# A dense half step's down projection by seven quarter products in sequence, with the sums of its weights formed and stored during the gate and up products

## The chip, the cores and the metric

The kernel runs on one core of a Trainium2 chip. The metric is the time of one execution on the device in microseconds (us), as the median of several runs; less is better. Times without a unit below are microseconds.

## What is computed

One layer of a decoder for 1024 prompt tokens and 8 x 8 sample tokens, 1088 in all, with a model width of 1024. It has a dense half step, a mixer (sparse attention and a gated delta rule) and a second dense half step. The change is in the two half steps:

```python
def swiglu(x, w_gate, w_up, w_down):
    return (jax.nn.silu(x @ w_gate) * (x @ w_up)) @ w_down

def ffn_half_step(x, w_gate, w_up, w_down, g, b):
    return layer_norm(DEEP_ALPHA * x + 0.5 * swiglu(x, w_gate, w_up, w_down), g, b)
...
        xp = ffn_half_step(xp, ffn1_w_gate[l], ffn1_w_up[l], ffn1_w_down[l], ln1_g[l], ln1_b[l])
...
        xp = mixer_residual(xp, att, gdn, w_o[l], ln2_g[l], ln2_b[l])
...
        xp = ffn_half_step(xp, ffn2_w_gate[l], ffn2_w_up[l], ffn2_w_down[l], ln3_g[l], ln3_b[l])
```

`w_gate` and `w_up` are 1024 x 2816, `w_down` is 2816 x 1024, everything in float32.

## The kernel before

Both half steps are `ffn_two` (L189), called at L3789 and L3892. It has two parts, and each engine's list of work is written out by hand in a block of its own; engines meet at counting semaphores only, and each works through its list in order.

**Precision.** A float32 operand is split into a high part, rounded on the scalar engine (ACT), and a low part, the rest, made on the vector engine (DVE). A product is then three matmuls: high by high, high by low, low by high. Weights pass through a ring of five places, `w_hi` and `w_lo`.

**Part one, gate and up products.** 22 phases (`phase` on ACT and DVE), an even one for gate, the next one for up, each pair for 256 of the 2816 hidden columns. In a phase, eight quarter products are replaced by seven (a scheme of Strassen and Winograd): the input's seven forms (`home_form_hi`, `home_form_lo`) stay on chip, the weights' four sums are made by `mix` (L793 to L804). A product is 24 matmuls of 272 columns (`product`, L438), so a phase has 168. The seven products use four pairs of banks in the order 0, 1, 2, 0, 1, 2, 3; the vector engine and the scalar engine empty them (`first_p`, `sum_v`, `third_p`, `sum_w`; L638, L644 and L877 to L909). The fourth product needs pair 0 again, which the scalar's copy L638 frees, and the fifth needs pair 1, which the vector's first add, L877, frees. After an up phase the vector multiplies silu(gate) by up (L918), and SP stores the result h in memory (L322).

Beside the phases the scalar engine sums rows of 1024 weights (`row_sum`, L611), for the means that the layer norm takes off: 22 jobs "d" of `w_down`, and in the first half 8 jobs "o" of the mixer's output weights ahead of them. GpSimd (POOL) loads each job's rows into one buffer, `raw_row`, once the sum before is done (L377). `row_jobs` sets how many jobs a phase has: in the first half two in each of phases 0 to 8 and one after that; in the second half one, but two in phase 20. A phase's first job is summed after the high part of the next phase's first weight, a second one at the end of the scalar's phase (in phase 20 ahead of the next weights). In phases 6 to 12 the vector adds a residual row (`sum_stream`, L857).

**Part two, down product.** 132 units (`half_unit`, L471): three slices of 364 tokens, by two halves of the outputs, by 22 blocks of 128 hidden rows. A unit is 12 matmuls of 364 columns into four banks, while the other four are emptied (`add`, L931). GpSimd loads h back slice by slice (`split_load`, L364) through two buffers, ACT and DVE split it (L624, L847) into `home_splits`, and weights come on SP's queue (L294), 256 KB a unit. The layer norm of a slice runs beside the next slice; the last one's is the tail. In the last phase of part one the first five splits stand between the adds of `phase`.

## Time and profile before

| what | us |
|---|---|
| median of 3 runs | 2907.86 (2907.15 to 2910.32) |
| profiled execution | 2915.13 |
| its span, first to last instruction | 2913.5 |
| TensorE (PE) busy | 2652.0 |
| vector engine (DVE) busy | 1861.4 |
| scalar engine (ACT) busy | 1239.0 |
| part one of the first half ends, of the second | 523.9, 2627.7 |
| part two of the first half ends, of the second | 794, 2897 |

Busy time of an engine is the time in which it has an instruction at work; matmuls are pipelined, so the mean duration of one is longer than the step from one to the next. An idle engine shows what ended its wait in brackets, as [4.53 <-ACT first_res L638]. PEclk is the granted clock of TensorE, 1.00 for 2.4 GHz and 0.50 for 1.2.

### The profile page before, as it was taken

The numbers are of one execution on the slowest core, as the hardware profiler recorded it, in microseconds if no ns is written. First come the engines' busy times: TensorE is split into PE (matmuls) and PEld (weight loads), VectorE is DVE, ScalarE is ACT, GpSimd is POOL, SyncE is SP. The second block draws the span as 40 slices with busy tenths as digits, with TensorE's granted clock in tenths as the row PEclk, the third lists the DMA queues.
The fourth block names the chain that finished last, engine by engine and source line by source line (L and its number), as shares of the span: only waits on it lengthen the run. The fifth ranks groups of instructions, "written<-read, shape, count | busy, mean of one in ns | idle before, by whom it ended". The sixth has DMA issues, their size and how long they took to land. (4 is left out here: it accounts for less than half of the span.)

```text
span 2913.5 us, 48333 instructions
## 1 busy us (share of the span) xinstructions
PE 2652.0 (91%) x18334; PEld 2433.5 (84%) x18334; DVE 1861.4 (64%) x3154; ACT 1239.0 (43%) x2142; POOL 299.7 (10%) x509
## 2 busy tenths in 40 slices
PE   5999999999989999968788788697959999999998
PEld 5999999999988799844588655366959999999998
DVE  6656666656465678738777578554476666666664
ACT  3433333545333557812355544353143333334553
POOL 0000000101000000006000000473000000001000
PEclk7999999999989999958899899899969999999999
DMA  5344333766341122225110200586123333237653
GB/s 183 118 145 151 106 101 100 224 205 187 91 120 43 45 75 75 82 90 117 44 40 23 60 16 23 148 246 203 30 90 108 122 128 118 81 113 264 197 190 110
DMA packets 279406, 336.04 MB, mean 115 GB/s; under 512 B 61265, under 2 KB 200865, under 8 KB 279176
## 3 DMA queue, kind: packets, MB, share of 16 engines
q1 hardware_dynamic: 211656, 206.29, 23.1%
q0 software_dynamic: 36832, 115.39, 12.0%
q10 hardware_dynamic: 30688, 11.27, 1.5%
q8 instruction: 147, 2.41, 0.3%
q14 instruction: 83, 0.68, 0.1%
HBM read 273.21 MB, written 59.64 MB: 114 GB/s over the span
## 5 line engine op out<-in xcount | busy, mean ns | idle before, releaser
L438 PE MATMUL ffn_ps<-home_form_hi,ffn_w_hi 128*128 128x272 f32 x2464 | 516.9, 291 | 54.4 <-DVE home_form_lo L834 44.6
L471 PE MATMUL ffn_ps<-home_splits,ffn_w_hi 128*128 128x364 f32 (+1 forms) x2112 | 522.7, 329 | 0.6 <-DVE home_splits L847 0.6
L438 PE MATMUL ffn_ps<-home_form_hi,ffn_w_lo 128*128 128x272 f32 x2464 | 514.8, 291 | 0.0
L438 PE MATMUL ffn_ps<-home_form_lo,ffn_w_hi 128*128 128x272 f32 x2464 | 513.4, 290 | 0.0
L438 PEld LDWEIGHTS ffn_ps<-home_form_hi,ffn_w_hi 128*128 128x128 f32 x2464 | 393.2, 191 | 56.5 <-issue 54.5
L438 PEld LDWEIGHTS ffn_ps<-home_form_lo,ffn_w_hi 128*128 128x128 f32 x2464 | 392.8, 191 | 0.0
L438 PEld LDWEIGHTS ffn_ps<-home_form_hi,ffn_w_lo 128*128 128x128 f32 x2464 | 389.8, 191 | 0.0
L471 PEld LDWEIGHTS ffn_ps<-home_splits,ffn_w_hi 128*128 128x128 f32 x2112 | 373.6, 188 | 0.8 <-issue 0.8
L471 PE MATMUL ffn_ps<-home_splits,ffn_w_lo 128*128 128x364 f32 (+1 forms) x1056 | 346.9, 329 | 0.0
L471 PEld LDWEIGHTS ffn_ps<-home_splits,ffn_w_lo 128*128 128x128 f32 x1056 | 198.9, 188 | 0.0
L828 DVE SCALAR_TENSOR_TENSOR ffn_w_lo<-first_ffn_raw_g,ffn_row_mean,ffn_w_hi 128x512 fp32r<-128x512 f32 x132 | 98.5, 751 | 112.1 <-ACT ffn_w_hi L587 112.1
L828 DVE SCALAR_TENSOR_TENSOR ffn_w_lo<-second_ffn_raw_g,ffn_row_mean,ffn_w_hi 128x512 fp32r<-128x512 f32 x132 | 98.1, 750 | 101.0 <-ACT ffn_w_hi L587 100.5
L587 ACT ACTIVATE ffn_w_hi<-first_ffn_raw_g,ffn_row_mean 128x512 fp32r<-128x512 f32 x132 | 95.1, 723 | 138.1 <-PE ffn_ps L471 108.4
L587 ACT ACTIVATE ffn_w_hi<-second_ffn_raw_g,ffn_row_mean 128x512 fp32r<-128x512 f32 x132 | 94.7, 721 | 124.7 <-PE ffn_ps L471 93.3
L578 ACT ACTIVATE ffn_w_hi<-ffn_w_lo_plain 128x512 fp32r<-128x512 f32 x88 | 55.4, 630 | 177.3 <-DVE ffn_w_lo_plain L802 163.4
L820 DVE TENSOR_TENSOR ffn_w_lo<-ffn_w_lo_plain,ffn_w_hi 128x512 fp32r<-128x512 f32 x88 | 60.9, 692 | 85.2 <-ACT ffn_w_hi L578 85.2
L2726 ACT ACTIVATE first_res<-main_scores_p,main_top_cand 128x768 bf16<-128x768 f32 (+2 forms) x96 | 99.0, 1034 | 33.2 <-DVE main_top_cand L2713 33.2
L377 POOL DMA_DIRECT2D ffn_raw_h<-in_ffn_w_down x44 | 23.3, 530 | 751.1 <-ACT ffn_raw_h L611 639.7
L93 PE MATMUL proj_ps_a<-first_x_hi,proj_w_hi 128*128 128x364 f32 x336 | 81.6, 353 | 15.5 <-DVE proj_w_lo L1517 14.0
L93 PEld LDWEIGHTS proj_ps_a<-first_x_hi,proj_w_hi 128*128 128x128 f32 x336 | 59.9, 199 | 27.8 <-issue 18.2
L578 ACT ACTIVATE ffn_w_hi<-ffn_w_two 128x512 fp32r<-128x512 f32 x44 | 27.8, 632 | 128.6 <-DVE ffn_w_two L796 128.6
L364 POOL DMA_DIRECT2D ffn_raw_h<-scratch_h x66 | 47.6, 721 | 333.5 <-DVE home_splits L847 291.7
(684 smaller groups left out, 5240.9 us busy)
## 6 DMA issues: line engine op xcount, KB each, us to landing
first_ffn_raw_g<-in_ffn_w_down SPq DMA_DIRECT2D x132, 256.0 KB, 3.0
second_ffn_raw_g<-in_ffn_w_down SPq DMA_DIRECT2D x132, 256.0 KB, 3.4
ffn_raw_h<-in_ffn_w_down POOLq DMA_DIRECT2D x44, 512.0 KB, 4.0
ffn_raw_h<-scratch_h POOLq DMA_DIRECT2D x44, 364.0 KB, 4.7
scratch_h<-first_res SPq DMA_DIRECT2D x22, 544.0 KB
scratch_h<-second_res SPq DMA_DIRECT2D x22, 544.0 KB, 4.5
first_ffn_raw_g<-in_ffn_w_gate SPq DMA_DIRECT2D x11, 1024.0 KB, 7.1
first_ffn_raw_u<-in_ffn_w_up SPq DMA_DIRECT2D x11, 1024.0 KB, 5.5
```

What stands on the lines that cost most here:

```text
L93: last = pe.matmul(out[:, s, 0:USED[s]], w(k), x(k)[:, s * SL:s * SL + USED[s]], start=start and n == 0 and p == 0, stop=stop and n == len ...
L364: pool.dma_start(raw_h[:, g % 2, :, 0:w], h_d[2 * c:2 * c + 2, :, sl * SL:sl * SL + w].rearrange("f p c -> p f c")).then_inc(s[f"h_in{g % ...
L377: pool.dma_start(raw_row, w_down[0, bass.ts(row, P), :]).then_inc(s["row_in"], 16)
L438: last = pe.matmul(ps[:, 2 * b + a, 0:QT], w[:, n % RING, k * P:(k + 1) * P], forms[i][x][:, k, a * QT:(a + 1) * QT], start=k == 0 and p = ...
L471: last = pe.matmul(ps[:, bank, 0:w], wt[:, unit % RING, a * P:(a + 1) * P], splits[:, h, x, 0:w], start=k == 0 and i == 0, stop=k == FB - ...
L578: act.activation(four(w_hi[:, n % RING, :]), src, ACT.Copy).then_inc(whi_done, 1)
L587: act.activation(w_hi[:, unit % RING, :], raw_half[:, n % 4, :], ACT.Identity, bias=row_mean[:, k:k + 1]).then_inc(whi_done, 1)
L820: dve.tensor_tensor(four(w_lo[:, n % RING, :]), src, four(w_hi[:, n % RING, :]).bitcast(F32), ALU.subtract).then_inc(wlo_done, 1)
L828: dve.scalar_tensor_tensor(w_lo[:, unit % RING, :], raw_half[:, n % 4, :], row_mean[:, k:k + 1], w_hi[:, unit % RING, :].bitcast(F32), ALU ...
L2726: act.activation(self.part(dump, i), self.score(i), ACT.Sign, bias=self.candidate(i), accum_out=self.count[:, i:i + 1]).then_inc(act_count ...
```

## The change

Part two becomes seven products of quarters as in part one. h is cut into four quarters (even and odd blocks of hidden rows, first and second half of the tokens), `w_down` into four (even and odd blocks, first and second half of the outputs). Each product sums over 11 blocks, for 512 outputs and 544 tokens, into all eight banks at once; products 0 to 5 follow each other, the seventh goes in two passes of half the outputs. All outputs stay on chip and are put together as products end.

- The four sums of h quarters are made by the vector engine after each multiply (`form_h`), and SP stores seven forms for each pair of phases instead of two blocks.
- The four sums of weight quarters are made by the vector engine in part one (`form_w`), out of the rows that the scalar engine sums. A job "w" is half of the columns of two blocks, so 22 jobs as before, of 512 KB in two loads; GpSimd stores the four sums (`scratch_w`) before it loads the next rows. A job's forms stand behind the low part of weight 3 of the next phase for a phase's first job, and at the start of the next phase for a second one.
- A row sum is two instructions of 512 columns, joined later (`join_means`). The second job of phase 20 is summed at the end of that phase, as all second ones are.
- The residual sum stands behind the low parts at the start of a phase instead of at the end of the one before, with one buffer instead of two.
- Part two has 88 units, the last 22 of half size. Eight splits of 544 columns stand in the last phase; later ones use four buffers.
- The layer norm runs on halves of the tokens: the second half of the tokens beside the last pass, the first half in the tail. The mixer reads its input in two pieces of 544 instead of three of 364, and the padding columns are set to 0.

```diff
 def row_jobs(first):
 
     jobs = [("o", k) for k in range(KT)] if first else []
-    jobs += [("d", k) for k in range(FB)]
+    jobs += [("w", b) for b in range(FB)]
...
+UNITS_OF = [(i, c, (0, 1, 2, 3)) for i in range(6) for c in range(PAIRS)]
+UNITS_OF += [(6, c, ms) for ms in ((0, 1), (2, 3)) for c in range(PAIRS)]
+AHEAD = 8
+SPLIT_ORDER = list(range(10)) + [11, 12, 13, 10] + list(range(14, 7 * PAIRS))
...
                 sp.wait_ge(s["multiplied"], j + 1)
-                for f in range(2):
-                    sp.dma_start(h_d[2 * j + f].rearrange("p (t c) -> p t c", t=2), gate[:, 2 * f:2 * f + 2, :]
-                                 ).then_inc(s["h_out"], 16)
+                for i, f in ((0, 0), (3, 2), (5, 3)):
+                    sp.dma_start(h_d[i, j], gate[:, f, :]).then_inc(s["h_out"], 16)
+                for n, (i, src) in enumerate(((4, turned_h[0]), (2, gate[:, 1, :]), (1, turned_h[1]),
+                                              (6, turned_h[2]))):
+                    sp.wait_ge(s["h_mixed"], 4 * j + n + 1)
+                    sp.dma_start(h_d[i, j], src).then_inc(s["h_out"], 16)
...
                 if b >= 1:
                     pool.wait_ge(s["row_summed"], b)
-                if kind == "d":
-                    pool.dma_start(raw_row, w_down[0, bass.ts(row, P), :]).then_inc(s["row_in"], 16)
+                if b >= 1 and jobs[b - 1][0] == "w":
+                    last = jobs[b - 1][1]
+                    pool.wait_ge(s["w_formed"], 4 * last + 4)
+                    pool.dma_start(ws_d[:, last // 2, :, (last % 2) * 256:(last % 2 + 1) * 256].rearrange(
+                        "f p c -> p f c"), w_forms).then_inc(s["w_stored"], 16)
+                if kind == "w":
+                    for j in range(2):
+                        pool.dma_start(chunk[:, j], w_down[0, bass.ts(row // 2 * 2 + j, P), :].rearrange(
+                            "p (i c) -> p i c", i=2)[:, :, (row % 2) * 256:(row % 2 + 1) * 256]
+                                       ).then_inc(s["row_in"], 16)
...
+            def down_unit(n):
+                i, c, ms = UNITS_OF[n]
+                unit = UNITS + n
+                pe.wait_ge(wlo_done, unit + 1)
+                pe.wait_ge(s["split"], SPLIT_ORDER.index(PAIRS * i + c) + 1)
+                h = PAIRS * (i % 2) + c
+                for at, m in enumerate(ms):
+                    if c == 0 and i == 0:
+                        pe.wait_ge(summed, 7 * PHASES - 7 + (3, 4, 6, 7)[m])
+                    elif c == 0:
+                        pe.wait_ge(s["added"], 4 * (i - 1) + m + 1)
+                        if m == 2 and i == 6:
+                            pe.wait_ge(s["rooted"], 1)
+                    for p, (w, x) in enumerate(((w_hi, 0), (w_hi, 1), (w_lo, 0))):
+                        for a in range(2):
+                            last = pe.matmul(ps[:, 2 * m + a, 0:QT], w[:, unit % RING, at * P:(at + 1) * P],
+                                             splits[:, h, x, a * QT:(a + 1) * QT],
+                                             start=c == 0 and p == 0, stop=c == PAIRS - 1 and p == 2)
...
+                for j in range(2):
+                    part = raw_row[:, j * 512:(j + 1) * 512]
+                    at = k // 2 * 2 + j
+                    ins = act.activation(part, part, ACT.Identity, accum_out=row_part[:, k % 2, at:at + 1])
+                ins.then_inc(s["row_summed"], 1)
...
+            def form_w(b):
+                kind, k = jobs[b]
+                if kind == "o":
+                    return
+                dve.wait_ge(s["row_summed"], b + 1)
...
+                    dve.wait_ge(s["w_stored"], 16 * k)
+                a11, a21, a12, a22 = chunk[:, 0, 0], chunk[:, 0, 1], chunk[:, 1, 0], chunk[:, 1, 1]
+                dve.tensor_tensor(w_forms[:, 0], a21, a22, ALU.add).then_inc(s["w_formed"], 1)
+                dve.wait_ge(s["w_formed"], 4 * k + 1)
+                dve.tensor_tensor(w_forms[:, 1], w_forms[:, 0], a11, ALU.subtract).then_inc(s["w_formed"], 1)
+                dve.tensor_tensor(w_forms[:, 2], a11, a21, ALU.subtract).then_inc(s["w_formed"], 1)
+                dve.wait_ge(s["w_formed"], 4 * k + 2)
+                dve.tensor_tensor(w_forms[:, 3], a12, w_forms[:, 1], ALU.subtract).then_inc(s["w_formed"], 1)
+
+            def form_h(j):
+                dve.wait_ge(s["multiplied"], j + 1)
...
+                dve.tensor_tensor(turned_h[0], g3, g1, ALU.subtract).then_inc(s["h_mixed"], 1)
...
+                dve.tensor_tensor(turned_h[2], g2, turned_h[1], ALU.subtract).then_inc(s["h_mixed"], 1)
...
             def phase(q):
                 upper, j = q % 2 == 1, q // 2
+                if not upper and q:
+                    form_h(j - 1)
...
+                if 6 <= q < 13:
+                    sum_stream(q - 5)
+                for b in jobs_of[q - 1][1:] if q else ():
+                    form_w(b)
+                if q == PHASES - 1:
+                    join_means()
```

How the lists move, at three places. The first is GpSimd's list in part one of the first half, from the last four jobs "o" on. `ffn_raw_h` is the one buffer for rows, `first_res<-scratch_x` a residual row, `scratch_w` the store of the forms. Before:

```order
L380 DMA ffn_raw_h<-in_w_o 128x1024 [waits ffn1_row_summed] x4
L377 DMA ffn_raw_h<-in_ffn_w_down 128x1024 [waits ffn1_row_summed]
L389 DMA first_res<-scratch_x 128x1088 [waits ffn1_x_made,ffn1_x_out1,ffn1_x_out0]
L377 DMA ffn_raw_h<-in_ffn_w_down 128x1024 [waits ffn1_row_summed] x2
L389 DMA first_res<-scratch_x 128x1088
```

With the change:

```order
L431 DMA ffn_raw_h<-in_w_o 128x1024 [waits ffn1_row_summed] x4
L426 DMA ffn_raw_h<-in_ffn_w_down 128x2x256 [waits ffn1_row_summed]
L426 DMA ffn_raw_h<-in_ffn_w_down 128x2x256
L440 DMA first_res<-scratch_x 128x1088 [waits ffn1_x_made,ffn1_x_out1,ffn1_x_out0]
L422 DMA scratch_w<-first_res 128x4x256 [waits ffn1_w_formed,ffn1_row_summed]
L426 DMA ffn_raw_h<-in_ffn_w_down 128x2x256 x2
```

From the second job "w" on, a store that waits for the forms stands ahead of every load.

The second place is the vector's list at the start of phase 6 of the first half, from the multiply to the add of product 1. Before:

```order
L918 TENSOR_TENSOR first_res<-first_res 128x4x544 [waits ffn1_summed,ffn1_silu_done]
L857 TENSOR_TENSOR first_res<-first_res 128x1088 [waits ffn1_residual_summed,ffn1_x_in0]
L804 TENSOR_TENSOR ffn_w_lo_plain<-first_ffn_raw_g,ffn_w_two 128x512 [waits tables_in]
L820 TENSOR_TENSOR ffn_w_lo<-ffn_w_lo_plain,ffn_w_hi 128x512 [waits ffn1_whi_done]
L820 TENSOR_TENSOR ffn_w_lo<-first_ffn_raw_g,ffn_w_hi 128x512 [waits ffn1_whi_done]
L877 TENSOR_TENSOR first_res<-first_res,ffn_ps 128x544 [waits ffn1_multiplied,tables_in,ffn1_copied]
```

With the change, behind the multiply (L1035 now):

```order
L925 TENSOR_TENSOR home_plain<-first_res 128x544 [waits ffn1_h_out,ffn1_multiplied]
L927 TENSOR_TENSOR first_res<-first_res 128x544 [waits ffn1_h_mixed]
L929 TENSOR_TENSOR home_plain<-first_res 128x544 [waits ffn1_h_mixed]
L931 TENSOR_TENSOR first_res<-first_res,home_plain 128x544 [waits ffn1_h_mixed]
L868 TENSOR_TENSOR ffn_w_lo_plain<-first_ffn_raw_g,ffn_w_two 128x512 [waits tables_in]
L884 TENSOR_TENSOR ffn_w_lo<-ffn_w_lo_plain,ffn_w_hi 128x512 [waits ffn1_whi_done]
L884 TENSOR_TENSOR ffn_w_lo<-first_ffn_raw_g,ffn_w_hi 128x512 [waits ffn1_whi_done]
L965 TENSOR_TENSOR first_res<-first_res 128x1088 [waits ffn1_residual_summed,ffn1_x_in]
L913 TENSOR_TENSOR first_res<-ffn_raw_h 128x256 [waits ffn1_w_stored,ffn1_row_summed]
L915 TENSOR_TENSOR first_res<-first_res,ffn_raw_h 128x256 [waits ffn1_w_formed]
L916 TENSOR_TENSOR first_res<-ffn_raw_h 128x256
L918 TENSOR_TENSOR first_res<-ffn_raw_h,first_res 128x256 [waits ffn1_w_formed]
```

Four operations of `form_h` and, where the phase before has a second weight job, four of `form_w` now stand ahead of the add of product 1, which is the next row (L989).

The third place is the vector's list in the last phase of part one, where the first splits (`home_splits`) stand between the adds that free the banks (first half; the second is alike). Before:

```order
L881 TENSOR_TENSOR first_res<-first_res 128x544 [waits ffn1_summed,ffn1_copied]
L847 TENSOR_TENSOR home_splits<-ffn_raw_h,home_splits 128x2x364 [waits ffn1_split_high] x2
L888 TENSOR_TENSOR first_res<-first_res,ffn_ps 128x544 [waits tables_in]
L828 SCALAR_TENSOR_TENSOR ffn_w_lo<-first_ffn_raw_g,ffn_row_mean,ffn_w_hi 128x512 [waits ffn1_whi_done] x2
L896 TENSOR_TENSOR first_res<-first_res,ffn_ps 128x544 [waits ffn1_summed,tables_in]
L898 TENSOR_TENSOR first_res<-first_res 128x544 [waits ffn1_summed]
L847 TENSOR_TENSOR home_splits<-ffn_raw_h,home_splits 128x2x364 [waits ffn1_split_high]
L902 TENSOR_TENSOR first_res<-first_res,ffn_ps 128x544 [waits tables_in]
```

With the change:

```order
L993 TENSOR_TENSOR first_res<-first_res 128x544 [waits ffn1_summed,ffn1_copied]
L958 TENSOR_TENSOR home_splits<-ffn_raw_h,home_splits 128x544 [waits ffn1_split_high] x2
L1000 TENSOR_TENSOR first_res<-first_res,ffn_ps 128x544 [waits tables_in]
L898 SCALAR_TENSOR_TENSOR ffn_w_lo<-first_ffn_raw_g,ffn_row_mean,ffn_w_hi 128x512 [waits ffn1_whi_done] x2
L1008 TENSOR_TENSOR first_res<-first_res,ffn_ps 128x544 [waits ffn1_summed,tables_in]
L1010 TENSOR_TENSOR first_res<-first_res 128x544 [waits ffn1_summed]
L958 TENSOR_TENSOR home_splits<-ffn_raw_h,home_splits 128x544 [waits ffn1_split_high] x2
L1015 TENSOR_TENSOR first_res<-first_res,ffn_ps 128x544 [waits tables_in]
L898 SCALAR_TENSOR_TENSOR ffn_w_lo<-first_ffn_raw_g,ffn_row_mean,ffn_w_hi 128x512 [waits ffn1_whi_done]
L958 TENSOR_TENSOR home_splits<-ffn_raw_h,home_splits 128x544 [waits ffn1_split_high] x2
L1025 TENSOR_TENSOR first_res<-first_res,ffn_ps 128x544 [waits ffn1_summed,tables_in]
```

Two splits instead of one stand ahead of the adds of product 5 (L1015) and product 6 (L1025), and each pair waits for loads that GpSimd may issue once the pair before is split.

## Rows read from the trace of the kernel before

**Rows 1.** The page, granted clock of TensorE in 40 slices of the span, in tenths.
```profile
PEclk7999999999989999958899899899969999999999
```

**Rows 2.** Chain of waits, second half: start us, us, engine, tile, line, count.
```profile
2174.91 312.94 PE ffn_ps L438 x2496
...
2488.76 21.05 PE ffn_ps L438 x168
...
2668.37 63.95 PE ffn_ps L471 x384
...
2753.53 69.58 PE ffn_ps L471 x420
```

**Rows 3.** The page, costliest groups: busy us, mean ns | idle us before, releaser.
```profile
L471 PE MATMUL ffn_ps<-home_splits,ffn_w_hi 128*128 128x364 f32 (+1 forms) x2112 | 522.7, 329 | 0.6 <-DVE home_splits L847 0.6
...
L471 PE MATMUL ffn_ps<-home_splits,ffn_w_lo 128*128 128x364 f32 (+1 forms) x1056 | 346.9, 329 | 0.0
```

**Rows 4.** Timeline of DVE, start of phase 8 of the first half: start us, us.
```profile
227.77 0.72 DVE L909 TENSOR_TENSOR first_res<-first_res,ffn_ps 128x544 f32<-128x544 f32 x1 [1.65 <-PE ffn_ps L438]
228.41 0.69 DVE L802 TENSOR_TENSOR ffn_w_lo_plain<-first_ffn_raw_g 128x512 f32<-128x512 f32 x1
229.79 0.69 DVE L820 TENSOR_TENSOR ffn_w_lo<-ffn_w_lo_plain,ffn_w_hi 128x512 fp32r<-128x512 f32 x1 [0.70 <-ACT ffn_w_hi L578]
230.40 2.42 DVE L918 TENSOR_TENSOR first_res<-first_res 128x2176 f32<-128x2176 f32 x1
232.73 1.29 DVE L857 TENSOR_TENSOR first_res<-first_res 128x1088 f32<-128x1088 f32 x1
233.94 0.68 DVE L804 TENSOR_TENSOR ffn_w_lo_plain<-first_ffn_raw_g,ffn_w_two 128x512 f32<-128x512 f32 x1
235.32 0.69 DVE L820 TENSOR_TENSOR ffn_w_lo<-ffn_w_lo_plain,ffn_w_hi 128x512 fp32r<-128x512 f32 x1 [0.70 <-ACT ffn_w_hi L578]
...
236.53 0.71 DVE L877 TENSOR_TENSOR first_res<-first_res,ffn_ps 128x544 f32<-128x544 f32 x1
```

**Rows 5.** Timelines of POOL, ACT and PE around the stall of phase 7, first half.
```profile
204.82 0.53 POOL L389 DMA_DIRECT2D first_res<-scratch_x  x1 [21.40 <-DVE first_res L854]
205.34 0.53 POOL L377 DMA_DIRECT2D ffn_raw_h<-in_ffn_w_down  x1
211.85 0.53 POOL L377 DMA_DIRECT2D ffn_raw_h<-in_ffn_w_down  x1 [5.98 <-ACT ffn_raw_h L611]
...
210.41 1.06 ACT L611 ACTIVATE ffn_raw_h<-ffn_raw_h 128x1024 f32<-128x1024 f32 x1 [7.81 <-DMA ffn_raw_h<-in_ffn_w_down]
211.37 0.19 ACT L611 ACTIVATION_READ_ACCUMULATOR ffn_raw_h<-ffn_raw_h 128x1 f32 x1
...
214.12 0.79 PE L438 MATMUL ffn_ps<-home_form_hi,ffn_w_hi 128*128 128x272 f32 x2 [4.53 <-ACT first_res L638]
```

**Rows 6.** Groups of POOL: busy us, mean ns of one | idle us before, releasers.
```profile
L364 POOL DMA_DIRECT2D ffn_raw_h<-scratch_h x66 | 47.6, 721 | 333.5 <-DVE home_splits L847 291.7 <-ACT ffn_raw_h L611 26.6 <-DMA out_y_prompt<-home_plain 9.7
...
L370 POOL DMA_DIRECT2D first_res<-scratch_x x3 | 2.7, 903 | 0.0
```

**Rows 7.** Chain of waits, second half: a row load alone, a split load.
```profile
2597.42 4.63 DMA ffn_raw_h<-in_ffn_w_down
...
2626.10 3.76 DMA ffn_raw_h<-scratch_h
```

**Rows 8.** Timeline of ACT, end of phase 8: SiLU, then the first copy of phase 9.
```profile
251.75 2.01 ACT L679 ACTIVATE first_res<-first_res 128x2176 f32<-128x2176 f32 x1
253.67 0.60 ACT L638 ACTIVATE first_res<-ffn_ps 128x544 f32<-128x544 f32 x1
```

**Rows 9.** Stretches after the stall: us, PE, PEld, DVE, ACT, POOL busy (count), PEclk, DMA, GB/s.
```profile
214.00:216.00 2.00, 1.88 (x8) 1.91 (x9) 1.47 (x3) 2.00 (x4) 0.00 (x0) 0.50 0.88 348
216.00:218.00 2.00, 2.00 (x14) 2.00 (x13) 1.69 (x3) 1.20 (x3) 0.16 (x1) 0.72 0.73 209
```

**Rows 10.** Chain of waits, the tail: the last addition on POOL.
```profile
2903.82 2.33 POOL home_plain L414
```

More of the change, by code:

```diff
@@ L474, in half_unit, with variances @@
                         last.then_inc(s["down_filled"], 1)
                 last.then_inc(done, 1)
[L477 to L480 removed]
+            def variances(t, bank):
+                pe.wait_ge(s["squares_summed"], 7 * (2 - t))
+                for u, (t0, w) in enumerate(tiles_of[t]):
+                    c = t0 - t * TOKS
+                    last = pe.matmul(ps[0:w, bank, u:u + 1], square_sum[:, c:c + w], ones_mean[:, 0:1],
@@ new lines, in weigh, with root @@
+            def weigh(k):
+                if first:
+                    return
+                if k == 0:
+                    act.wait_ge(s["shift_in"], 32)
+                i, t, m = squares_of[k]
+                act.activation(out_block(i, t, m), out_block(i, t, m), ACT.Copy, scale=g_col[:, 4 * i + m:4 * i + m + 1]
+                               ).then_inc(s["weighted"], 1)
+            def root(t, bank):
+                act.wait_ge(s["eps_set"], 1)
+                act.wait_ge(s["var_set"], 1)
+                act.wait_ge(s["var_done"], 2 - t)
+                tiles = tiles_of[t]
+                whole_tiles = sum(w == P for _, w in tiles)
+                act.activation(var[:, t, 0:whole_tiles], ps[:, bank, 0:whole_tiles], ACT.Sqrt, bias=eps[:, :])
+                for u in range(whole_tiles, 5):
+                    w = tiles[u][1]
+                    last = act.activation(var[0:w, t, u:u + 1], ps[0:w, bank, u:u + 1], ACT.Sqrt, bias=eps[0:w, :])
+                last.then_inc(s["rooted"], 1)
@@ new lines, in add @@
+            def add(n, m):
+                i = UNITS_OF[n][0]
+                if m == UNITS_OF[n][2][-1]:
+                    dve.wait_ge(done, UNITS + n + 1)
+                else:
+                    dve.wait_ge(s["down_filled"], filled_before(n, m))
+                a, t = {0: (0, 0), 1: (1, 0), 2: (1, 1), 3: (0, 0), 4: (1, 0), 5: (0, 1), 6: (1, 0)}[i]
+                out = out_block(a, t, m)
+                if m == 0 or (i == 6 and m == 2):
+                    if i == 0:
+                        dve.wait_ge(s["h_out"], 112 * PAIRS)
+                        dve.wait_ge(s["step_made"], 1)
+                    elif i in (1, 2):
+                        dve.wait_ge(s["added"], 4 * i)
+                    else:
+                        dve.wait_ge(s["added"], 4 * i)
+                        dve.wait_ge(s["x_added"], {3: 1, 4: 2, 5: 3, 6: 4}[i])
+                other, op = {0: (mean_first, ALU.subtract), 1: (out_block(0, 0, m), ALU.add),
+                             2: (mean_step, ALU.add)}.get(i, (out, ALU.add))
+                dve.scalar_tensor_tensor(pieces(out), bank_pair(m), 0.5, pieces(other), ALU.mult, op
+                                         ).then_inc(s["added"], 1)
@@ new lines, in join, with add_x @@
+            def join(a, b):
+                dve.wait_ge(s["added"], 12 if a == 0 else 20)
+                out = out_of(0, 1) if a == 0 else out_of(1, 1)
+                dve.tensor_tensor(out, out_of(1, 1), out_of(1, 0), ALU.add).then_inc(s["joined"], 1)
+            def add_x(n):
+                i, t = ((0, 0), (1, 1), (0, 1), (1, 0))[n]
+                dve.wait_ge(s["joined"], 1 if n < 3 else 2)
+                dve.wait_ge(s[f"x_back{n % 2}"], 16 * (n // 2 + 1))
+                dve.scalar_tensor_tensor(out_of(i, t), x_parts[n % 2], ALPHA, out_of(i, t), ALU.mult, ALU.add
+                                         ).then_inc(s["x_added"], 1)
@@ L1056, in _ @@
[L1056 to L1069 removed]
+                keep(0)
@@ new lines, in _ @@
+                return
+            dve.wait_ge(s["inverted"], 2)
+            for u, half in ((0, 0), (2, 0), (4, 0), (0, 1), (2, 1), (4, 1)):
+                w = HALF_TILES[0][u][1]
+                part = slice(half * 512, half * 512 + 512)
+                dve.wait_ge(s["turned"], 10 + TURNED[u][half])
+                dve.scalar_tensor_tensor(row_of(0, u)[0:w, part], ps[0:w, LAST_BANK[u][half], :],
+                                         rstd[0:w, 0, u:u + 1], b_row[0:w, part], ALU.mult, ALU.add
+                                         ).then_inc(s["last_dve"], 1)
```

796 lines of the change are left out of this document (392 added, 404 removed).

## The prediction

> **What bounds the kernel now.** The slices of the span come first: in both dense halves the granted clock of TensorE is 9 or more in nearly every slice [rows 1]. The chain of waits then shows who sets the pace there. It runs through TensorE's own matmuls for hundreds of microseconds: 2496 of the gate and up products in 312.94, and in the down part 384 in 63.95 and 420 in 69.58 [rows 2]. So a matmul of 272 columns costs 125.4 ns, one of 364 costs 166.1 ns (804 in 133.53), and a phase of 168 is 21.05 [rows 2]. Both parts are bound by TensorE; what takes matmuls out is paid at once, and what is added on the other engines is free until a phase no longer fits in 21.05. The costliest groups give the count of the down part, 2112 + 1056, so 1584 a half [rows 3].
>
> **1. Fewer columns in the down part.** Before: 132 units of 12 matmuls, 1584 x 166.1 ns = 263.1. After: six products of 11 x 4 x 6 matmuls and the seventh in two passes, 1848 of 272 columns. They read the same kind of operands, alternate between two banks and load weights for every matmul as the gate products do, so I take 125.4 ns: 231.7. That is **-31.4 a half, -62.8** in all.
>
> **2. The phases get two new jobs on the vector engine.** Times below count from a phase's start; phase 8 of the first half starts at 227.77 [rows 4]. *form_h* is four subtractions of 544 columns, .72 to .75 from one to the next: 3.0 in every even phase, behind the multiply (L918), ahead of the add of product 1 (L877). That add starts at 8.76 (236.53) in a phase with a residual sum (L857). Product 4 needs its bank and starts after four products of 3.0, at 12.05. With form_h the add ends at 12.5 there: .5 late in phases 6, 8, 10 and 12, and in time in even phases without a sum (11.3). **+2.0** in the second half, **+.5** in the first (phase 12; the earlier ones fall under 3). *form_w* is four operations of 256 columns. With .69 for 512 and .72 for 544 [rows 4] one is .45, all four 1.65. In a phase with one weight job it stands behind the low part of weight 3, where the vector waits for product 6 anyway: nothing. If that cover were gone it would be 1.65 x 22.
>
> **3. Where two weight jobs fall in a phase, they become a chain.** This is the term to follow. One buffer carries the rows in, the sums and the forms, so each job is now: GpSimd stores the last forms and loads the next rows; the scalar engine sums; the vector makes four forms; then GpSimd again. Before, GpSimd waited for the scalar engine alone. In the first half phases 4 to 8 have two weight jobs each, A and B. Call L the time from the last form to the scalar engine's start on the next rows.
> L: from the scalar's end (211.56) to GpSimd's issue is .29; two transfers of 544 and 512 KB issued at 204.82 and 205.34 let the scalar start at 210.41, 5.6 later [rows 5]; store and two half loads are as many bytes, with an issue more of .7 (GpSimd takes .72 for 256 pieces, .90 for 1024 [rows 6]). **L = 6.6.** Bounds: one load alone took 4.63 [rows 7], so 4.9; a store of 4.6 that must end before a load of 4.6 begins, so 9.5. I take the pair of transfers, as the nearest row.
> The Trainium skill (DMA: Bandwidth & Descriptors, Anatomy of one DMA) gives 2.0 us plus bytes over 436 GB/s for a transfer from this queue, an estimate of 3.2 for 512 KB where the trace has 4.63. By it L would be about 4.7, the loss below 21 and the sum -28.
> One round. From B's landing in an odd phase: two sums 1.24 (1.06 and .18 for one of 1024 [rows 5]), SiLU 1.92, copy .6 [rows 8], two high parts 1.1, low part .7, residual sum 1.2, form_w 1.65: 8.4 (7.2 in phase 5, which has no sum). In an even phase the vector's own list is longer than L: add .64, mix and low 2.0, multiply 2.4, form_h 3.0, mix .7, high and low parts 1.9, sum 1.2, form_w 1.65: 13.45 from A's last form, as long as L is under 7. From A's landing: sums 1.2, two high and two low parts 2.0, three adds 2.0, low .6, form_w 1.65: 7.4, since the vector stands in front of the low parts of weights 1 and 2 and those behind the sums. A round from A to A is 2L + 15.8 (2L + 14.6 in the first) or L + 20.85: 29.0 or 27.4 against 21.05.
> A's last form is at 21.0 in phase 4; five rounds later, in phase 9, at 108.9 + 8L. The add of product 1 in phase 10 ends 12.6 later; without stalls product 4 would start at 138.3. So TensorE loses 8L - 16.8 = **+36.0** (22 and 64 at the bounds, with 5 added at the upper one for even phases). The mechanism shows already now: once, the scalar stood 7.81 in front of a late load and TensorE idled 4.53 [rows 5]; the granted clock then was 0.50, the lower of its two levels, and 22 matmuls took 3.88 [rows 9] where 2.76 would do, another 1.1. That stall lies in these phases and is replaced: **-5.6**.
> The Trainium skill (Trainium Kernel Development and Optimization, Best Practices) asks for double buffers so that transfers overlap with work; the one buffer here goes against it, and the trace agrees with its 4.53.
>
> **4. Second half, phase 20.** Jobs 20 and 21 meet there. B lands 7 into phase 21; sums, SiLU and copy put the first copy at 11 instead of by 9.05; form_w and the joined means put the add at 16.0 where 14.05 would do: **+4.0**. B's store then stands ahead of the first two split loads, which land at 21. The vector waits in front of split 0 (21.5), 2 (27.6) and 4 (34), each a load behind the last; a split load took 3.76 to the scalar's start [rows 7]. Between them stand the adds that free the banks. Unit 0 starts at 25.0, gets its third pair at 30.0 and its fourth at 36.2: **+8.5** (3 to 13), and a clock fall, **+1.1**. In the first half no job is in the way and only the fourth pair is late: **+2** (0 to 4).
>
> **5. The rest.** At each change of product the vector adds four bank pairs (.7 each) while TensorE does the other three (.75 each); its low part and split of the unit before leave .25 in hand: **+1.5** for twelve changes. Splits and weights per unit cost either engine 1.4 of 3.0: nothing. Transfers per half fall from 132 weight loads of 256 KB to 88, 22 of half size; per pair of phases the h forms write 1.9 MB instead of 1.1 and the sums store 1, under work. Tail: two squares less, one tile more; the last addition on GpSimd (2.33) stays [rows 10]: 0 (-2 to +3).
>
> **Sum.** -62.8 + 2.5 + 36.0 - 5.6 + 4.0 + 8.5 + 1.1 + 2 + 1.5 = **-12.8**, taken as -12. The profiled execution took 2915.13 (span 2913.5), so 2903 for such a one; the median, 2907.86, is 7.3 lower: **2896 us**. The first half gains nothing, the second about 16.
>
> **Rivals.** *The chain never reaches TensorE* (L far under 4.9, or the scalar's place in the queue is later than I read): for it speaks that busy shares leave the vector a third idle; against it the 4.53 of one late load. First half +2.5 instead of 38, second start 3 instead of 14: some -59, **2849**. *The store holds the load back*: L = 9.5. For it: each hand-over is a write and a read on one queue, in 1 KB pieces, beside 2 MB of h forms; against it the pair of transfers in 5.6. First half +64, second start +6 more: some +22, **2930**, slower. It decides from L = 8.4 on, where the sum passes +5.8. *The changes of product stall*: adds late by 1.5 at fourteen boundaries, since all eight banks end together and the margin is .25: +20, **2916**. Against it: nothing else is due on the vector there.
>
> **Chances.** Forecast .62, its own range 2872 to 2911 (L 4.9 to 8, second start 3 to 13); chain hidden .12, since in-order queues leave little room for it; store ahead .17; boundaries .09. What a measurement of this kernel can tell from no change is about 0.2%, 5.8 us. Faster: .48 of the .62 and .12, together .60; within: .11 of the .62, .04 and .05 of the last two, .20; slower: .03, .13 and .04, .20. The range, 2870 to 2922, leaves out the hidden chain and the upper half of the store-ahead case.
>
> **What would show it.** Right: matmuls of the down part at 125 ns, 1848 a half in about 232; idle time of TensorE in phases 5 to 10 of the first half, 36 in all, put down to the copy out of its bank or the add of product 1, with the scalar waiting for rows; phases 11 to 20 at 21.05; phase 21 and unit 0 of the second half together some 14 longer. Wrong: if the scalar's sums never wait, term 3 falls; if down matmuls take over 130 ns or idle between units, term 1 does; if stalls stand at each eleventh unit, the last rival.

## Result and the profile after

The change made the kernel slower: 2921.17 us (median of 7 runs, 2915.76 to 2928.04) against 2907.82 (7 runs, 2905.26 to 2911.68) on the same chip, a ratio of 1.0039 with a 95% interval of 1.0026 to 1.0051. The forecast was 2896, faster.

The stages, from the first and last start of the gate, up and down matmuls in one profiled execution of each kernel (spans 2913.5 and 2924.3):

| stage | before | after | difference | in the forecast |
|---|---|---|---|---|
| ahead of the first product | 32.2 | 30.8 | -1.4 | 0 |
| first half, part one | 491.9 | 533.5 | +41.6 | +30.9 |
| first half, part two, with its tail | 269.7 | 238.8 | -30.9 | -28.7 |
| mixer | 1345.8 | 1350.2 | +4.4 | 0 |
| second half, part one | 488.2 | 496.0 | +7.8 | +6 |
| second half, part two | 269.5 | 256.6 | -12.9 | -21 |
| tail | 16.2 | 18.4 | +2.2 | 0 |

The change does not touch the mixer's own work except for its first reads. In the profiles of the experiments below, whose edits don't touch it either, the mixer took 1337.1 to 1348.8, so the 4.4 of one execution can't be told from nothing. Two stages stand out: part one of the first half, 11 worse than forecast, and part two of the second, 8 worse.

**The down part is what was promised.** On the page of the changed kernel the granted clock, and the groups of the down matmuls that answer to [rows 3]:

```profile
PEclk8998999999989999958899999899969999999999
L508 PE MATMUL ffn_ps<-home_splits,ffn_w_hi 128*128 128x272 f32 x2464 | 416.1, 291 | 9.8 <-DVE second_res L1025 3.8
...
L508 PE MATMUL ffn_ps<-home_splits,ffn_w_lo 128*128 128x272 f32 x1232 | 255.9, 289 | 0.0
```

2464 + 1232 are 3696, so 1848 a half. Two stretches of the first half's part two (us, PE busy and its count, PEclk, DMA share, GB/s):

```profile
680.00:720.00 40.00, 40.00 (x319) 1.00 0.75 237
720.00:760.00 40.00, 40.00 (x319) 1.00 0.57 165
```

40 us for 319 matmuls is 125.4 ns. Two changes of product fall in these stretches, and no idle time. The same row in the second half has four matmuls less:

```profile
2750.00:2790.00 40.00, 40.00 (x315) 1.00 0.67 214
```

That is 127 ns at the same granted clock, and a full unit of 24 matmuls starts 3.04 after the one before instead of 3.01, some 2.3 for the half. No run shows why.

**Part one of the first half.** The waits of TensorE there (us in all, times, longest):

```profile
PE ffn_ps L480 <- ACT first_res L693: 28.7, 6, 6.1
PE ffn_ps L480 <- DVE home_form_lo L943: 13.7, 2, 10.5
PE ffn_ps L480 <- DVE first_res L989: 5.2, 5, 2.0
PE ffn_ps L480 <- DVE ffn_w_lo L884: 4.4, 1, 4.4
```

The second and fourth rows belong to the start. The first is the chain: TensorE waits for the copy out of its bank, and that copy stands on the scalar engine behind the sums of a second weight job. Two windows of phase 6, the first right behind such a wait:

```profile
200.80:204.40 3.60, 3.57 (x16) 0.53 0.83 298
212.00:215.60 3.60, 3.60 (x31) 1.00 0.22 83
```

After a wait of 5.24 the granted clock is 0.53, close to the lower of its two levels, and 3.6 us bring 16 matmuls instead of 31. One round of the chain, in the timelines of ACT, DVE and POOL (start us, us):

```profile
198.85 0.63 ACT L666 ACTIVATE ffn_raw_h<-ffn_raw_h 128x512 f32<-128x512 f32 x1 [4.57 <-DMA ffn_raw_h<-in_ffn_w_down]
...
205.22 0.42 DVE L918 TENSOR_TENSOR first_res<-ffn_raw_h,first_res 128x256 f32<-128x256 f32 x1
...
206.20 0.77 POOL L422 DMA_DIRECT2D scratch_w<-first_res  x1 [11.09 <-DVE first_res L918]
206.97 1.42 POOL L426 DMA_DIRECT2D ffn_raw_h<-in_ffn_w_down  x2
...
212.33 0.63 ACT L666 ACTIVATE ffn_raw_h<-ffn_raw_h 128x512 f32<-128x512 f32 x1 [9.14 <-DMA ffn_raw_h<-in_ffn_w_down]
```

The last form ends at 205.64 and the scalar starts on the next rows at 212.33: L is 6.69 here. Over the ten rounds of the chain L is 6.5 to 7.0 eight times, and 9.75 and 8.67 in the other two; the mean is 7.17, the median 6.7. The phases, by the start of the copy L693, last 30.3, 28.7, 29.2, 27.3, 29.2, 26.1 and 22.2 us for phases 4 to 10, where the even pace is 21.05: 45.6 over it.

The chain also began late. In phase 4 the vector's add of product 3 stood 5.01 for the stores of the h forms. On SP their issue took from 141.18 to 146.79:

```profile
153.66 0.72 DVE L1000 TENSOR_TENSOR first_res<-first_res,ffn_ps 128x544 f32<-128x544 f32 x1 [5.01 <-DMA scratch_h<-first_res]
...
141.18 1.36 SPq L359 DMA_DIRECT2D scratch_h<-first_res  x3
...
145.85 0.94 SPq L363 DMA_DIRECT2D scratch_h<-first_res  x1
```

So the first weight forms ended at 161.80 (the last of the four is 161.38 plus .42). The phase starts at 136.10 by the prediction's measure, the add that ends the phase before: 25.7 after it, where the prediction had 21.0.

A part of this belongs to this one execution. Runs 3 and 4 below leave the first half as it is; in their profiles the stage took 530.1 and 530.2 instead of 533.5, the wait of 5.01 was 3.1 both times, the first weight forms ended 23.8 into phase 4, and L has a mean of 7.00 and 7.04. What an edit of the first half is worth is therefore given below against both.

**Second half, part one.** The chain of waits from one pair of phases with a residual sum to the next:

```profile
2305.77 2.43 DVE second_res L1035
2308.22 0.74 DVE home_plain L925
2308.98 0.74 DVE second_res L927
2309.75 0.74 DVE home_plain L929
2310.51 0.73 DVE second_res L931
...
2313.82 1.20 DVE second_res L965
2315.03 0.64 DVE second_res L989
2315.80 30.32 PE ffn_ps L480 x240
```

The multiply, the four h forms, the residual sum and the add of product 1 are the path; from one such add to the next, 2315.03 to 2358.03, it is 43.0, where two phases without a sum are 42.1. That is .9 for each of four pairs.

**The start of part two, second half.** What TensorE waited for there, from its timeline:

```profile
2653.35 0.77 PE L508 MATMUL ffn_ps<-home_splits,ffn_w_hi 128*128 128x272 f32 x4 [2.39 <-DVE second_res L1015]
2658.18 1.27 PE L508 MATMUL ffn_ps<-home_splits,ffn_w_hi 128*128 128x272 f32 x4 [3.81 <-DVE second_res L1025]
```

These are the third and fourth bank pairs of unit 0, as forecast, though 6.2 instead of 8.5.

**The last pass of the second half**, which the prediction did not look at. Timelines of SP's queue, ACT, DVE and PE:

```profile
2886.23 0.34 SPq L381 DMA_DIRECT2D out_y_prompt<-home_plain  x1
2886.62 1.26 SPq L332 DMA_DIRECT2D second_ffn_raw_g<-in_ffn_w_down  x2
2892.59 0.34 SPq L381 DMA_DIRECT2D out_y_prompt<-home_plain  x1
2892.98 0.43 SPq L332 DMA_DIRECT2D second_ffn_raw_g<-in_ffn_w_down  x1
...
2889.55 0.51 ACT L635 ACTIVATE ffn_w_hi<-second_ffn_raw_g,ffn_row_mean 128x256 fp32r<-128x256 f32 x1 [3.79 <-DMA second_ffn_raw_g<-in_ffn_w_down]
...
2897.38 0.51 ACT L635 ACTIVATE ffn_w_hi<-second_ffn_raw_g,ffn_row_mean 128x256 fp32r<-128x256 f32 x1 [5.18 <-DMA second_ffn_raw_g<-in_ffn_w_down]
...
2897.92 0.48 DVE L898 SCALAR_TENSOR_TENSOR ffn_w_lo<-second_ffn_raw_g,ffn_row_mean,ffn_w_hi 128x256 fp32r<-128x256 f32 x1 [4.33 <-ACT ffn_w_hi L635]
...
2899.11 2.46 DVE L1175 SCALAR_TENSOR_TENSOR home_plain<-ffn_ps,ffn_rstd_tok,home_plain 128x1024 f32<-128x1024 f32 x2
...
2900.53 1.68 PE L527 MATMUL ffn_ps<-main_ident,second_res 128*64 128x128 f32 x8 [3.76 <-DVE home_plain L1175]
```

Read it upward from the last row. TensorE waits for a row tile of the vector. The row tile stands on the vector behind a low part, which waits for the scalar's high part, which waits for a weight. The load of that weight was issued on SP at 2892.98 behind the store of an earlier row tile, which had to wait until the vector had made it. It is a circle through four engines. Behind it the granted clock fell to 0.72 in 2900 to 2906.

### The profile page after: what moved, and what is told of

Its sections match the earlier page's. It is cut to its first block and busy times, and to the rows that moved or that the text cites. A ratio compares the mean times of both kernels' runs of the same rounds, so it can differ in the third digit from the quotient of the medians.

```text
span 2924.3 us, 50073 instructions
## 1 busy us (share of the span) xinstructions
PE 2618.6 (90%) x18865; PEld 2389.2 (82%) x18865; DVE 1968.5 (67%) x3421; ACT 1199.8 (41%) x2204; POOL 408.6 (14%) x687
## 5 line engine op out<-in xcount | busy, mean ns | idle before, releaser
L480 PE MATMUL ffn_ps<-home_form_hi,ffn_w_hi 128*128 128x272 f32 x2464 | 523.1, 294 | 90.5 <-DVE home_form_lo L943 45.4
L508 PE MATMUL ffn_ps<-home_splits,ffn_w_hi 128*128 128x272 f32 x2464 | 416.1, 291 | 9.8 <-DVE second_res L1025 3.8
L508 PEld LDWEIGHTS ffn_ps<-home_splits,ffn_w_hi 128*128 128x128 f32 x2464 | 351.4, 190 | 13.8 <-DVE second_res L1025 4.0
L508 PE MATMUL ffn_ps<-home_splits,ffn_w_lo 128*128 128x272 f32 x1232 | 255.9, 289 | 0.0
L406 POOL DMA_DIRECT2D home_plain<-scratch_h x138 | 74.1, 537 | 311.4 <-DVE home_splits L958 300.8
L958 DVE TENSOR_TENSOR home_splits<-home_plain,home_splits 128x544 fp32r<-128x544 f32 x138 | 99.2, 719 | 0.5
L679 ACT ACTIVATE home_splits<-home_plain 128x544 fp32r<-128x544 f32 x138 | 88.8, 644 | 0.6 <-DMA home_plain<-scratch_h 0.6
L666 ACT ACTIVATE ffn_raw_h<-ffn_raw_h 128x512 f32<-128x512 f32 x88 | 54.3, 620 | 78.3 <-DMA ffn_raw_h<-in_ffn_w_down 78.3
L426 POOL DMA_DIRECT2D ffn_raw_h<-in_ffn_w_down x88 | 62.7, 714 | 125.1 <-POOLq L4014 110.9
L93 PE MATMUL proj_ps_b<-first_x_hi,proj_w_hi 128*128 128x364 f32 x336 | 78.0, 340 | 1.7 <-DVE proj_w_lo L1642 1.7
```

The source lines that it names most:

```text
L93: last = pe.matmul(out[:, s, 0:USED[s]], w(k), x(k)[:, s * SL:s * SL + USED[s]], start=start and n == 0 and p == 0, stop=stop and n == len ...
L406: pool.dma_start(raw_of[split_slot(e)], h_d[i, c]).then_inc(s[f"h_in{split_slot(e)}"], 16)
L426: pool.dma_start(chunk[:, j], w_down[0, bass.ts(row // 2 * 2 + j, P), :].rearrange("p (i c) -> p i c", i=2)[:, :, (row % 2) * 256:(row % 2 ...
L480: last = pe.matmul(ps[:, 2 * b + a, 0:QT], w[:, n % RING, k * P:(k + 1) * P], forms[i][x][:, k, a * QT:(a + 1) * QT], start=k == 0 and p = ...
L508: last = pe.matmul(ps[:, 2 * m + a, 0:QT], w[:, unit % RING, at * P:(at + 1) * P], splits[:, h, x, a * QT:(a + 1) * QT], start=c == 0 and ...
L666: ins = act.activation(part, part, ACT.Identity, accum_out=row_part[:, k % 2, at:at + 1])
```

## Experiments

Each run is one edit of the changed kernel, compared with the kernel before on the same chip; the changed kernel itself stands at 1.0039 in this measure. Times are medians.

**1. The jobs on the output weights leave part one.**

```diff
-    jobs = [("o", k) for k in range(KT)] if first else []
-    jobs += [("w", b) for b in range(FB)]
+    jobs = [("w", b) for b in range(FB)]
...
-        n = 2 if first and q < 9 else 1
+        n = 1
...
+                if first and e in OUT_LOADS:
...
+                        pool.dma_start(b_row[dst, :], w_rows[0, rows, :]).then_inc(s["out_in"], 16)
...
+                if first and n in OUT_SUMS:
...
+                    act.activation(b_row, b_row, ACT.Identity, accum_out=w_means[:, k:k + 1]).then_inc(s["out_summed"], 1)
```

> The eight jobs on the mixer's output weights move out of part one of the first half into its part two, each in a buffer that is free there, summed by the scalar engine at every fourth unit from 8 on. Part one of the first half then has one weight job a phase and two in phase 20, as the second half has. Theory (two weight jobs in a phase form a chain through the one buffer): phases 4 to 10 come back to 21 each, and part one of the first half, 533.4 in the changed kernel, comes to 494 (490 to 499), near the 495.9 of the second; the sums in part two cost 0 to 2; time 2883 (2877 to 2890). Rival (the added transfers, 1.9 MB of h forms for a pair of phases and 0.5 MB of weight sums a job, slow the phases whatever the number of jobs): part one stays above 515 and the time above 2903.

Measured: ratio 0.9922 (0.9907 to 0.9938), 2887.95 beside 2911.27 of the kernel before. Part one of the first half took 492.3, phases 4 to 10 last 19.8 to 22.3 and the waits of TensorE that remain there are

```profile
PE ffn_ps L487 <- DVE home_form_lo L955: 13.8, 2, 9.8
PE ffn_ps L487 <- DVE first_res L1001: 4.5, 6, 1.2
PE ffn_ps L487 <- DVE ffn_w_lo L896: 4.1, 1, 4.1
PE ffn_ps L487 <- ACT first_res L700: 1.2, 1, 1.2
```

The 28.7 is gone, and the last row is one wait, in phase 21. The edit also halves the weight jobs of phases 4 to 8 and takes the other jobs' loads away, so the rows of 140 to 280 us matter: the changed kernel's, then this one's (us, PE busy and its count, PEclk, DMA share, GB/s).

```profile
140.00:280.00 140.00, 118.74 (x875) 0.91 0.50 168
```

```profile
140.00:280.00 140.00, 137.98 (x1097) 1.00 0.54 183
```

More was moved in each microsecond here than where TensorE waited, so it was not the rate of the traffic: it was the second weight job of a phase. Part two of the first half became 7.5 longer, not 0 to 2, in the main since the double job of phase 20 now stood in front of its first splits too (waits of 4.1 and 1.9 there), as in the second half.

**2. Row loads ahead of the store.**

```diff
-                    pool.dma_start(ws_d[:, last // 2, :, (last % 2) * 256:(last % 2 + 1) * 256].rearrange(
-                        "f p c -> p f c"), w_forms).then_inc(s["w_stored"], 16)
                 if kind == "w":
                     for j in range(2):
                         pool.dma_start(chunk[:, j], w_down[0, bass.ts(row // 2 * 2 + j, P), :].rearrange(
...
+                if b >= 1 and jobs[b - 1][0] == "w":
+                    pool.dma_start(ws_d[:, last // 2, :, (last % 2) * 256:(last % 2 + 1) * 256].rearrange(
+                        "f p c -> p f c"), w_forms).then_inc(s["w_stored"], 16)
```

> GpSimd issues a job's two row loads ahead of the store of the forms of the job before; the loads overwrite the rows only, which the forms have read by then. Chain theory: from the last form to the scalar engine's start on the next rows goes from 6.6 to about 5.6 (one issue of .76 less in front, and the landing less crowded); with a slope of 8 part one of the first half falls by 8 (5 to 11), time 2913. Rival (the store itself holds the load back, the load landing only behind it): 6.6 becomes under 4.5, part one falls by 17 or more, time under 2905. Rival (transfers in general): no change.

Measured: ratio 0.9974 (0.9962 to 0.9986), 2902.73; part one of the first half 513.5, 20.0 shorter than in the changed kernel's profile and 16.6 shorter than in runs 3 and 4. L is 4.7 to 6.1 with a mean of 5.18, so 2.0 shorter, or 1.84 against runs 3 and 4. The first forms of phase 4 ended 1.9 earlier than in the changed kernel's profile but no earlier than in runs 3 and 4, so that part is not this edit's. 16.6 over 1.84 is a slope of 9, where the prediction had 8. L stands between the two theories (5.6 and under 4.5), the time on the rival's side or at its edge. The transfers of the changed kernel, then those of this one, in 140 to 300 us (count, KB each, median us from issue to landing):

```profile
ffn_raw_h<-in_ffn_w_down POOLq DMA_DIRECT2D x22, 256.0 KB, 4.6
scratch_w<-first_res POOLq DMA_DIRECT2D x10, 512.0 KB, 3.5
```

```profile
ffn_raw_h<-in_ffn_w_down POOLq DMA_DIRECT2D x24, 256.0 KB, 3.5
scratch_w<-first_res POOLq DMA_DIRECT2D x11, 512.0 KB, 4.5
```

Whichever is issued first lands 3.5 after its issue, and the one behind it takes 1.0 to 1.1 longer than that from its own issue. The store does not have to end before the load begins, which would give 7; but it costs its issue (.77) and 1.1 of landing. The Trainium skill (DMA: Bandwidth & Descriptors, Two DMAs through the same engine are not ordered) says that descriptors within one queue of one DMA engine start in order and are pipelined. These landings agree: the later transfer lands later, but not by the whole 3.5 of the one ahead of it.

**3. Row stores behind the weight loads.** The five stores of the last pass move on SP's list behind the loop that issues the weight loads.

```diff
-                if n - 2 in turn_at:
-                    u = turn_at[n - 2]
...
             if not first:
-                sp.wait_ge(s["rows_made"], 5)
...
+                for u in range(5):
+                    t0, w = HALF_TILES[1][u]
+                    sp.wait_ge(s["rows_made"], u + 1)
+                    sp.dma_start(out_rows(t0, w), row_of(1, u)[0:w, :]).then_inc(s["rows_out"], 16)
```

> In the last pass of the second half SP issues the remaining weight loads first and the stores of finished output rows after them. Theory (a circle: a row store on SP stands ahead of a weight load, the scalar waits for that weight, the vector's low part waits for the scalar, and the vector's next row stands behind that low part): the waits of the scalar for rows of weights in 2880 to 2900 go, TensorE's 4.1 in front of the turned tiles goes below 1 and the granted clock stays at 1.00 there; second part two 256.7 becomes 249 (246 to 252), time 2914. Rival (the vector's own list is too long for the last pass): 0 to -2.

Measured: ratio 1.0011 (1.0000 to 1.0023), 2914.8; part two of the second half 249.6, 7.0 shorter, the tail unchanged at 18.4. The scalar no longer waits for weights and TensorE no longer waits for a row; two stretches of its last 20 us:

```profile
2874.00:2884.00 10.00, 10.00 (x85) 1.00 0.25 93
2884.00:2894.00 10.00, 10.00 (x84) 1.00 0.41 150
```

The circle is shown, and what it cost: the order of two entries in SP's list.

**4. The double job of the second half in phase 1 instead of phase 20.**

```diff
-        n = 2 if first and q < 9 else 1
+        n = 2 if (first and q < 9) or (not first and q == 1) else 1
```

> Second half only: the two weight jobs of phase 20 become one, and phase 1 has two. Theory: the last phase and the start of part two lose the scalar's wait and the store ahead of the first splits; last phase of part one 4 shorter, TensorE's 6.2 idle in the first 10.8 of part two falls to 2 or less and the clock no longer falls; phase 1 to 3 cost up to 2 more; time 2912 (2908 to 2916). Rival (the first splits are late by their own loads and places between the adds, as in the first half where TensorE idles 1.5): gain 4 only from the last phase, 2917. Rival (moved, not removed): the double costs in phases 1 to 3 what it cost in phase 20, no change.

Measured: ratio 1.0004 (0.9994 to 1.0015), 2911.86; second part one 493.5 (-2.5), part two 250.9 (-5.7). TensorE's waits at the start of part two fall from 6.2 to one of 2.0, and the 2.5 in phase 21 to .4. The first theory held; in front of the splits the double job was worth 8 (profiles) to 10 (medians) more than in phase 1. What it costs early: phases 1 to 3 of the second half last 64.7 here and 63.0 in the changed kernel, so 1.7; in the first half of run 7 below, where it stands in phase 1 too, they last 64.9, and 63.0 in run 1.

**5. The residual sum later in its phase.**

```diff
-                if 6 <= q < 13:
-                    sum_stream(q - 5)
                 for b in jobs_of[q - 1][1:] if q else ():
...
                 mix(q + 1, 2)
+                if 6 <= q < 13:
+                    sum_stream(q - 5)
                 low(q + 1, 1)
```

> The residual sum (1.28) moves from the start of a phase, ahead of the add of product 1, to behind the add of product 3 and the mixes, where the vector waits for the scalar's high part. Theory (with form_h the sum is one operation too many ahead of the add of product 1): pairs of phases with a sum go from 43.0 to 42.1, four in the second half, so its part one 496.0 becomes 492.5 (491.5 to 494.5); in the chain phases of the first half the sum leaves the rounds of phases 6 to 9, 533.5 becomes 527 (524 to 531); time 2912. Rival (the vector is late by its total work, wherever the sum stands): no change in the second half.

Measured: ratio 0.9998 (0.9988 to 1.0009), 2909.63; second part one 491.9 (-4.1), first part one 524.5 (-9.0 against the changed kernel's profile, -5.6 against runs 3 and 4, where 2.5 to 9.5 were expected; its phases 10 and 12 come back to 21.0 and 19.8, from 22.2 and 20.7). What bound these pairs was not the vector's total work but what stands ahead of the add of product 1.

**6. The residual rows of the first half one phase later.**

```diff
-        stream_at = {jobs_of[4 + k][0]: k for k in range(KT)}
+        stream_at = {jobs_of[4 + first + k][0]: k for k in range(KT)}
...
-                if 6 <= q < 13:
-                    sum_stream(q - 5)
+                if 6 + first <= q < 13 + first:
+                    sum_stream(q - 5 - first)
```

> First half only: the residual rows are loaded and summed one phase later (from phase 5 and 7 on). In the changed kernel the vector stood 5.01 in phase 4 for the stores of the h forms, issued beside a residual load of 544 KB and two row loads, so that the first weight forms of the chain came 4.7 late. Theory (the residual load next to them holds these stores up): that wait falls under 2 and part one of the first half by 4 (2 to 5); time 2917. Rival (the stores are late by the row loads or by their own number, or the wait moves to the next pair): no change within 1.5.

Measured: ratio 1.0016 (1.0006 to 1.0026), 2916.23. The vector's waits for the stores of h forms in this part one come to

```profile
DVE first_res L1000 <- DMA scratch_h<-first_res: 2.8, 4, 1.0
```

where there were 7.1, the longest 5.0; the one in phase 4 is .3 now. Part one took 527.9, 5.6 less than in the changed kernel's profile but 2.2 less than in runs 3 and 4, where the wait was 3.1: the 2.2 is what the edit can claim, just inside the expected 2 to 5. The medians, with their intervals, can't tell the two apart. In 136 to 160 us the seven stores took 5.5 to 6.3 to land (medians by source) in the changed kernel and in runs 2 to 5, and 3.8 to 3.9 here. So GpSimd's residual load of 544 KB, issued .3 ahead of them, had held up transfers of SP's queue. The Trainium skill (DMA: Bandwidth & Descriptors, Issuing engines are not separate DMA queues) says that transfers of all issuing engines interleave on the same DMA engines; these medians agree.

**7. Edits 1, 3, 4 and 5 together**, the double job in phase 1 in both halves.

> Together: the jobs on the output weights in part two of the first half; the double weight job in phase 1 of both halves; row stores behind the weight loads in the last pass; the residual sum later in its phase. If the four work on different stretches they add up: first part one 492.3 - 3 (sum) = 489, first part two 246.3 - 6 = 240, second part one 493.5 - 3.5 = 490, second part two 249.6 - 6 = 243.5; against the changed kernel -44.5, +1, -6, -13, so 2859 (2852 to 2868). Rival (what one edit frees another wait takes up): 2875 or more.

Measured: ratio 0.9828 (0.9814 to 0.9842), 2861.08 beside 2911.23: 50 under the kernel before. The stages: 487.7, 241.4, mixer 1348.0, 489.5, 243.9, tail 18.5, each of the four within 1.5 of the expected sum. One wait of TensorE is left at the start of part two, 1.49 for the add of product 6. In the first half there is one more, 2.69 at the first change of product: the scalar engine stood 3.38 for rows of the first output-weight sum that was moved there, and the vector's adds stood behind the low part that needed it. So that move is not free in part two.

**8. The same, with the row loads ahead of the store.**

> The four edits of the run before and the row loads issued ahead of the store. With one job a phase the row loads have some 10 us in hand (10.2 to 11.0 from the last form to the next sum in the changed kernel's later phases), so the chain theory expects 0 (-2 to 0, from phase 1 alone). Rival (the order of store and load is worth something in every phase, by less crowded transfers): -5 or more.

Measured: ratio 0.9822 (0.9808 to 0.9835), 2857.39. The intervals overlap widely, and the four stages differ from those of run 7 by -.7, +.9, -.7 and +.4: no difference that can be told. Where a job has ten us in hand, the order of store and load shows no gain in these stages; in run 2 it was worth 17 to 20 in one.

## Why the prediction was wrong

**Term 1, -62.8, was right in the main.** 1848 matmuls of 272 columns a half, at 125.4 ns in the first half and some 127 in the second, where that is 2.3 more than forecast. Run 7 gets 50 of it.

**Term 3, the chain, was right as a mechanism and mis-sized: "8L - 16.8 = +36.0" came out as 44 to 47.** The gross loss is the 41.6 of the stage (38.3 in runs 3 and 4) and the 5.6 of the old stall that it replaced. Two inputs failed. "A's last form is at 21.0 in phase 4" was 25.7, and 23.8 in runs 3 and 4: the vector's list of phase 4 was added up from durations, without its wait for the seven stores of h forms, which the edit had made from two; run 6 brings the wait to .3. And "L = 6.6" is what most rounds show, but some behind the forms of second jobs take longer, two of them 9.75 and 8.67, so the mean is 7.17 (7.00 and 7.04 in runs 3 and 4), and 8 times the excess is 3 to 4.6. What held those is open. In this stage of the changed kernel and of runs 3 to 6, a row load that took more than 5 us to land always had a load of 1 MB of gate or up weights of SP in flight, issued 2.8 to 4.0 ahead of the pair, though not every load beside one was late; without one the most was 4.96. Run 5 has late ones, up to 6.5, with no residual load beside them. But no run took the weight loads away. The rest, some 2, is not settled; phase 10, which lasts 22.2 and comes back to 21.0 when the residual sum is moved (run 5), is about half of it.

**The sum missed a circle of 7.0 in the last pass of the second half.** The prediction costed the splits and weights of a unit and the tail, and had SP's row stores nowhere. The lists that it follows are those of GpSimd, the vector and the scalar; the row stores stand between weight loads on SP's. Run 3 moves five entries and gets the 7.0 back.

**Term 4 was about right.** Forecast 4.0 in phase 21 and 9.6 in front of unit 0; measured 3.6 (2.5 and 1.2 of waits) and 6.2 with the clock at 0.50 behind it. Run 4 gives back 8.2 in the profile, 10 in the medians.

**Term 2 was low**: 2.0 for four pairs, measured .9 for each, 3.6, and 4.1 came back in run 5. **Term 5's 1.5 for changes of product was low too.** No wait is marked there, but by the starts of the matmuls the two units around a change take 6.5 instead of 6.0 at the first three changes of the first half, 6.3 at the next two, and show nothing at the last; with the second half that is 3.7. The last pass also waits 1.0 and 1.1 for the layer norm's root. The tail took 2.2 more, inside its bounds.

**The rivals.** The chain was not hidden. The store ahead did not make L 9.5, yet it is worth 1.8 to 2.0 of it (run 2): the prediction took the pair of transfers as one price and did not ask what L would be without the first. The changes of product cost .2 to .5 each, not 1.5.

Together: the sum was -12.8 and the spans differ by +10.8. Of the 23.6 between them 10.7 are the chain's stage (7.3 of them in runs 3 and 4), 8.1 the second part two (the circle's 7.0 in it), 2.2 the tail, 1.8 the second part one, and 4.4 the mixer, unsettled; the other two stages give back 3.6. A gain of 12, left over between 63 saved and 36 lost in one term, had no room for these, and the sign went with them. That 2921 stands at the edge of the range 2870 to 2922 says little for the sum: the range was widened for a longer L, and L brought no more than 4.6 of the excess.

## What to carry to other kernels

When a step is given a second hand-over through one buffer (load, sum, form, store, load), its phase is paid by the length of that round, and what decides is how many such rounds meet in a phase, not how many bytes they move: spreading the jobs (run 1) took 38 to 41 us off that stage while more bytes were moved per microsecond. For every engine that issues transfers write its list in order beside the change, and ask of each waiting entry whose data stands behind it; both terms missed here were waits for transfers, seen on the vector and TensorE but set in the lists of SP and GpSimd. A change whose gain is in one stage and whose costs are in the others should be tried with its side work moved elsewhere before it is given up: here the same seven products ended 1.0039 or 0.9828.

## What was not expected of the hardware

Two transfers on GpSimd's queue, 512 KB each (one as two halves), land 3.5 and 4.5 after their own issue in either order; so the one ahead adds about 1.0 to the landing of the next, not its whole length. And transfers of different issuing engines hold each other up by more: seven stores of 272 KB on SP landed in about 6.0 with a load of 544 KB on GpSimd's queue issued .3 ahead of them, and in 3.8 without it. The same matmuls of 272 columns step at 125.4 ns in one half and some 127 in the other, with a granted clock of 1.00 in both.
